# The first attention walks its token tiles from the last to the first

**Trace summary.** The page is one execution under the profiler, slowest core; times in us unless marked ns, Lnnn a source line. Parts: engine busy times, 40 slices in busy tenths (PEclk is TensorE's granted clock), DMA queues, the critical chain, the costliest instruction groups (busy, mean ns, idle before and its releaser), DMA issues.

```text
span 815.0 us, 11870 instructions
## 1 busy us (share of the span) xinstructions
PE 767.8 (94%) x4244; PEld 596.1 (73%) x4244; DVE 534.8 (66%) x734; ACT 464.3 (57%) x697; POOL 181.2 (22%) x173
## 2 busy tenths in 40 slices
PE   3999999999999999999999986999999999999992
PEld 3978789766667889888798875677777777777761
DVE  4445356477675445632264289988899898899975
ACT  4455633477766225532353061687778887877852
POOL 2920000000000102000000010224555544455332
PEclk9999999999999999999999997999999999999996
DMA  9835430000041533562201657799999999999935
GB/s 290 226 87 152 133 130 2 0 2 2 1 156 33 201 129 105 182 205 83 73 1 52 255 239 299 278 395 369 380 386 386 368 380 373 374 386 386 384 108 218
DMA packets 61664, 167.23 MB, mean 205 GB/s; under 512 B 7927, under 2 KB 35895, under 8 KB 49335
## 3 DMA queue, kind: packets, MB, share of 16 engines
q1 hardware_dynamic: 56376, 150.69, 49.9%
q0 software_dynamic: 4240, 12.80, 6.7%
q10 hardware_dynamic: 1008, 3.21, 1.1%
HBM read 153.42 MB, written 13.24 MB: 204 GB/s over the span
## 4 chain that ended last, share of the span: by engine, by line
PE 54%; DMA 17%; POOL 10%; DVE 8%; issue 7%; ACT 3%; POOLq 1%; ACTq 0%; DVEq 0%
DMA xod<-tok,yidx 16%; PE ps L1730 12%; PE ps L1732 12%; PE ps L1731 12%; POOL yidx L739 7%; PE ps L1938 4%; PE ps L1914 2%; PE ps L1978 2%; PE ps L1960 2%; PE ps L1933 2%; PE ps L1817 2%; POOL tok L750 1%; POOL spare L747 1%; DVE nmax L1429 1%; DVE wlo L1209 1%
## 5 line engine op out<-in xcount | busy, mean ns | idle before, releaser
L1201 DVE TENSOR_TENSOR wlo<-raw,whi 128x2048 fp32r<-128x2048 f32 x30 | 68.8, 2292 | 104.5 <-ACT whi L821 104.5
L1730 PE MATMUL ps<-whi,mhi 128*96 128x512 f32 (+1 forms) x288 | 114.2, 397 | 2.6 <-DVE mlo L1663 1.2
L1732 PE MATMUL ps<-whi,mlo 128*96 128x512 f32 (+1 forms) x288 | 113.6, 394 | 0.0
L1731 PE MATMUL ps<-wlo,mhi 128*96 128x512 f32 (+1 forms) x288 | 112.9, 392 | 0.0
L690 POOL TENSOR_SCALAR stat<-stat 128x1 f32<-128x1 f32 x18 | 12.6, 699 | 449.7 <-ACT tok L840 300.3
L1209 DVE TENSOR_TENSOR wlo<-arena,whi 128x2048 fp32r<-128x2048 f32 x40 | 91.6, 2291 | 14.9 <-ACT whi L834 14.8
L834 ACT ACTIVATE whi<-arena 128x2048 fp32r<-128x2048 f32 x40 | 76.7, 1918 | 29.1 <-PE ps L1732 29.1
L821 ACT ACTIVATE whi<-raw 128x2048 fp32r<-128x2048 f32 x30 | 57.3, 1910 | 62.3 <-PE ps L1732 62.2
L1730 PE MATMUL ps<-ahi,whi 128*128 128x512 f32 x192 | 76.0, 396 | 0.0
L1732 PE MATMUL ps<-ahi,wlo 128*128 128x512 f32 x192 | 75.5, 393 | 0.0
L1731 PE MATMUL ps<-alo,whi 128*128 128x512 f32 x192 | 75.5, 393 | 0.0
(11 more groups left out here) (334 smaller groups left out, 1659.2 us busy)
## 6 DMA issues: line engine op xcount, KB each, us to landing
arena<-in_exp_w_gate SPq DMA_DIRECT2D x30, 1024.0 KB, 18.9
arena<-in_exp_w_up SPq DMA_DIRECT2D x17, 1024.0 KB, 18.8
raw_a<-in_exp_w_down SPq DMA_DIRECT2D x16, 1024.0 KB
raw<-in_exp_w_up SPq DMA_DIRECT2D x15, 1024.0 KB
arena<-in_exp_w_down SPq DMA_DIRECT2D x9, 1024.0 KB, 26.6
raw<-in_exp_w_down SPq DMA_DIRECT2D x7, 1024.0 KB
raw<-in_w_in SPq DMA_DIRECT2D x5, 1024.0 KB
raw<-in_w_in SPq DMA_DIRECT2D x10, 512.0 KB
```

The costliest lines, as they stand in the source:

```text
L1201: v.tensor_tensor(wlo[:, n % SPLIT, :], raw[:, n % RAW, :], whi[:, n % SPLIT, :].bitcast(F32), ALU.subtract).then_inc(lo_done, 1)
L1730: mm(out_, ahi_, bhi_, start=first, stop=False)
L1731: mm(out_, ahi_, blo_, start=False, stop=False)
L1732: return mm(out_, alo_, bhi_, start=False, stop=last)
```

**Timings so far.**

- median of 3 runs: 819.99 us (816.44 to 821.48)
- profiled execution, its own time: 816.86 us
- its span in the profile: 815.0 us
- TensorE (PE) busy: 767.8 us, 94%
- VectorE (DVE) busy: 534.8 us, 66%
- ScalarE (ACT) busy: 464.3 us, 57%
- GpSimd (POOL) busy: 181.2 us, 22%
- mean granted TensorE clock: 0.983

**Computes.**

```python
h = rms_norm(x, mix_norm_g)
qa, ka, va, fa, ub, qc, ... = split(h @ w_in)
o_a = fox_attention(qa, ka, va, fa, b_f)        # 6 heads x 64, causal, with forget terms
o_b = pool_mixer(ub, w_pool, scale)
o_c = nsa_attention(qc, ...)                    # 6 heads: compressed, selected, window branches
x = x + concatenate([o_a, o_b, o_c]) @ w_out    # 1024 x 1024
x = x + memory_cross_attention(rms_norm(x), rms_norm(mem), ...)
x = x + hier_moe(rms_norm(x), ...)
return rms_norm(x, final_norm_g)
```

**Change tried.** The tiles of the first attention, and of the groups of `out0` and `out1`, are taken in the order 3, 2, 1, 0. `out2`, `out3` and everything behind them keep the order 0 to 3. The waits that count tiles go by the position in that order. The reload of `x` still loads tiles 0 to 3 in rising order, once the last forgetting-attention unit of the list has its scores; that unit now belongs to tile 0.

```diff
+        TILES_A = tuple(range(NT - 1, -1, -1))
@@ quarter
-                  [("H", t, b % 2, 512, eng if b % 2 else None) for t in range(tiles)])
+                  [("H", t, b % 2, 512, eng if b % 2 else None) for t in tiles])
 
         for b in range(4):
-            quarter(f"out{b}", wout, b, NT, "dve")
+            quarter(f"out{b}", wout, b, TILES_A if b < 2 else range(NT), "dve")
...
-            quarter(f"mv{b}", wv, b, MT, "act")
+            quarter(f"mv{b}", wv, b, range(MT), "act")
...
-            quarter(f"xo{b}", wo, b, NT, "dve")
+            quarter(f"xo{b}", wo, b, range(NT), "dve")
@@ units of the first attention
-        for i in range(NT):
+        for i in TILES_A:
             UN += [(i, "c", g, 0) for g in range(NSA_G)] + [(i, "f", h, i + 1) for h in range(FOX_H)]
             UN += [(i, b, 2 * p + e, i + 1) for p in range(NSA_H // 2) for b in "sw" for e in range(2)]
@@ Phase.place
                 i, p = divmod(q, self.outs)
+                if self.by == 2:
+                    i = TILES_A[i]
@@ ScalarE, attention
-                            if i >= 2:
-                                act.wait_ge(ph.pv_done, 9 * (i - 2) + 8)
+                            if TILES_A.index(i) >= 2:
+                                act.wait_ge(ph.pv_done, 9 * (TILES_A.index(i) - 2) + 8)
@@ TensorE, dense
-                        pe.wait_ge(ph.o_lo, ph.outs * (idx + 1))
+                        pe.wait_ge(ph.o_lo, ph.outs * ((TILES_A.index(idx) if ph is PA else idx) + 1))
```

**Forecast.** The prediction took TensorE to bound the first attention and the two output pieces behind it. With 0.6 us won at the front and 1.5 us lost at the end, 820 + 0.9 gave about 821 us, range 817 to 824.

**After the run.** Change in run time: -0.29%.

| | before | after |
|---|---|---|
| median | 817.26 us (20 runs) | 815.10 us (20 runs) |
| ratio | | 0.9971, 95% interval 0.9961 to 0.9982 |
| profiled execution, its own time | 816.86 us | 814.84 us |
| its span | 815.0 us | 813.0 us |
| TensorE busy | 767.8 us | 765.6 us |

The change is 0.3% faster: small, but beyond its interval. The three runs known before the prediction had a median of 819.99 us; twenty runs of the same kernel have 817.26 us.

A forecast was written before the change was run, and what follows sets the result against it.

The forecast's parts named there:

- TensorE bounds both stages: First attention and the two output pieces behind it: TensorE bounds both; no output tile can start earlier than now.
- The front wins 0.6 us: Front of the attention: three four-block scores give TensorE 1.1 us more work against the 0.87 us wait; 0.6 us won.
- The end loses 1.5 us: End of the attention: one-block units drain through a chain with little work to hide it; 1.5 us lost.
- The reload of the residual and the memory tokens cost nothing: Reload starts some 9 us before the attention's end, runs into the memory tokens' load; some 4 us more transfers fit; nothing counted.
- The rival, 829 us by transfers piling up: Behind the attention: residual and memory tokens over 12 us late, TensorE stands 9 us; 829 us; slower by over 1%: 0.06.

**Why the prediction was wrong.**

It forecast 821 us, range 817 to 824, against 820 us; measured were 815.1 us against 817.26 us. The forecast was 0.9 us slower, the result 2.2 us faster by the medians, 0.3% by the ratio. That the change would stay within 1% was right; the sign and the range were not.

**The main cause.** In rising order the attention began with one-block units. TensorE's own work on them is so short that it caught up with VectorE and ScalarE at once: a score and a transpose cost it 0.39 us, where VectorE's maximum, reciprocal and scaling of a unit took 0.59 us. It took 5.00 us to its first product with values, for about 2.7 us of work of its own (estimated from unstalled spacings of 0.28 us for a score and 0.11 us for a transpose). On four-block units TensorE is the slower of the two, 1.37 us against 1.19 us a unit, and with these in front it was busy all 8.62 us to that point. With the four-block tile alone moved to the front, and the rest still rising (so that it ends on three-block units), the attention took 103.50 us, against 104.97 us before and 103.43 us after the change: 1.47 of 1.54 us. With a two-block tile in front and the one-block tile last it took 104.34 us. By the same estimate 0.1 us of the ramp is still lost with four-block units in front, so the ramp won some 2.2 us and the rest of the stretch gave 0.7 us back; where, no run shows.

Point by point:

- *TensorE bounds both stages, the output pieces start after the whole attention in both orders.* Right for the output pieces, which took 21.90 us before and 21.92 us after, and for the heavy tiles. At the start of the one-block tile it was VectorE that set the pace, 0.59 us a unit.
- *The front wins 0.6 us, out of a marked wait of 0.87 us.* This step failed first. The term was sized by the one wait that the timeline marks. The loss of the ramp was an estimated 2.3 us, 1.05 us of it in marked waits and most of the rest in matmuls that overlap less behind a stop, and nearly all of it is gone with four-block units in front. The work that covers it was sized too small as well: three scores of four blocks were counted as 1.1 us longer than three of one block (0.86 against 0.49 us), but in unbroken rows they start 0.92 us apart against 0.28 us, 1.9 us more for three.
- *The end loses 1.5 us, because a one-block drain has little to hide its chain.* This step failed too, and it set the sign. The distance from the last maximum to `out0` fell from 5.24 to 2.54 us, and the waits marked in it went only from 0.18 to 0.49 us. What the place of the one-block tile costs was measured by moving it from second to last place behind a four-block front: 103.31 against 103.50 us, no loss. Its holes were counted as new at the end, though it has them anywhere: waits of 0.18 and 0.32 us stood in it before and stand in it after, and the wait of 0.57 us at its border with the two-block tile became one of 0.62 us. What the rest of the stretch gave back, 0.7 us by the estimate above, is half of the 1.5 us.
- *The reload of the residual and the memory tokens cost nothing.* Right. The reload was issued at 246.03 us, 13.9 us ahead of the end of the attention (9 us were forecast) instead of 29.3, and the memory tokens were squared 1.8 us earlier than before, as all else there: at 273.04 us, where it had been 274.82.
- *The rival, 829 us by transfers piling up.* It did not come: no wait of TensorE stands between `out0` and the memory transposes.
- *The range.* It was laid around the median of three runs, 819.99 us; twenty runs gave 817.26 us, so 2.7 us of the miss are the base, more than the change itself is worth. With the right sign and this base it would still have ended below 817 us.

Part of the pace of the one-block units is in VectorE's and ScalarE's durations. In the kernel before, VectorE's scaling L1443 took 0.29 us on 128x128, and 0.49 us on 128x512 in the kernel after (there L1446): four times the data in 1.7 times the time. The exponential took 0.37 and 0.69 us. The Trainium skill, "VectorE: DVE Perf Modes", section on the TRN2 errata, says that operations of these two engines that read SBUF pay a fixed extra cost for each instruction, which weighs less the larger the operand is. The scaling, which reads SBUF, agrees; the exponential, which reads PSUM, grows by 1.9 times for four times the data, so the runs show a fixed part for either source. The scores do not shrink that way: 0.28 us from start to start on one block, 0.92 us on four. So TensorE waits for the others on one block, and they keep up with it on four.

What stays open: where the 0.7 us are given back. 0.26 us of the difference between the two profiled spans lie ahead of the attention, where both kernels do the same, and the medians differ by 0.6 us more than the attention does. 1.54 us are 0.9981 of 817 us, inside the interval of the ratio, so nothing calls for a second cause, but none is excluded below that size. How the 2.3 us divide between a backlog of VectorE (two low parts of the pooling mixer, 1.41 us, right in front of its first maximum) and the chain of the one-block units was not separated: with the two parts made in steps 4 and 6 of the pipeline, in rising order, the first wait fell from 0.87 to 0.15 us, one of 0.65 us came behind it, and the stretch became 0.54 us longer.

**What to carry to other kernels.**

A software pipeline over units of unequal size may gain by beginning with those on which the bounding engine has the most work against the others, so that it has work while they fill the pipeline: compare the two engines' times for a unit of each size, here 0.39 against 0.59 us on one block and 1.37 against 1.19 us on four. Check that what follows consumes in the same order, as here 0.89 us hung on that: with the output pieces left rising, the first of them waited 0.80 us for the last output of the attention. Size a ramp by the distance from its first instruction to its first full step, less the bounding engine's own work, and not by the waits that the timeline marks. For a term of a few tenths of a per cent, take the base from many runs, and judge experiments by a stretch of the trace.

**What the runs showed of the hardware.**

The start of the attention moved between 155.58 and 160.68 us from one profiled execution to another, behind TensorE code that is the same in all. It went with the granted TensorE clock between 140 and 150 us: 1.00 in the execution that began at 155.58, 0.83 in those at 156.4 to 156.9, 0.52 in the one at 160.68. In finer slices TensorE ran at the lower of its two levels (0.50, which is 1.2 GHz) from about 142.4 to 145.8 us in the kernel before, and from about 140.4 to 150.6 us in the execution that began last; in the one that began first it stayed at 1.00. Ahead of each such stretch TensorE had been busy without a break from 100 us on, and what made the clock fall no run shows. The 5 us that this moves are three times what the change is worth.
